# A hybrid streaming encoder step on eight cores: six slots for incoming weight tiles, masks loaded as bf16 pairs, head loads at later items

## The chip, the cores and the metric

The kernel runs as one program on all eight cores of one Trainium2 chip, each core on its own rows of the output. The metric is device microseconds of the slowest core; lower is better. Before the change the median of 3 runs is 574.25 us.

## The reference

One layer of a streaming encoder, for a prompt of 2048 rows and for 32 new rows of a running stream that has 2048 cached rows; width 1024, 8 heads of 64, float32:

```python
h = LayerNorm(x)
xa, B, C, za, q, k, v, f, zb, gates = split(h @ w_in)          # 1024 x 6152
y_a = B * causal_conv3(C * xa) * silu(za)                      # width 512
logf = log_sigmoid(f + b_f)
logits[t, s] = q[t] . k[s] / 8 + sum(logf[s+1 .. t])           # s <= t, else -inf
y_b = softmax(logits) @ v * silu(zb)
mixed = sigmoid(g_a) * (y_a @ w_proj_a) + sigmoid(g_b) * (y_b @ w_proj_b)
y = LayerNorm(ALPHA * h + mixed @ w_out)
```

Outputs are y, k, v, logf and the last conv rows, for prompt and sample.

## The kernel before

**Tiling.** Every core owns 16 query rows of each 128-row block of the prompt (256 rows) and 4 of the 32 sample rows, and computes keys and values of all rows. float32 accuracy comes from splitting each operand in a high and a low part and adding three matmuls (`three`, lines 634 to 636). A weight tile is 128 x 1024 f32, 512 KB. It arrives in a raw slot, ScalarE copies it to the high part (`split_w`, line 996), VectorE subtracts to get the low part (`low_w`, line 1257), and then TensorE can use it and the raw slot is free again. High and low parts have three buffers each.

**Stages.** First eight chunks of 256 rows: load x, normalise, transpose, compute k and v and store them split to DRAM. Then 72 weight tiles, numbered m = 0 to 71. Items m = 0 to 31 (`KINDS`, the item stage) are projections of the core's own rows ("q", "xa", "c", "b", "za", "zb") and products with cached keys ("ck", short ones). After the items 20 to 30 stand pieces of the row maxima of the attention heads 0 and 1 (`EXTRA`; TensorE line 813, VectorE line 1407): TensorE may start a piece only when VectorE has read the one before, as they share a bank, and VectorE reads a piece of item m only after `low_w` of tile m + 3. Then 64 units (8 heads of 8 units, `logits` and `weigh`, lines 848 to 885) of attention, with the gates (m = 32 to 47) and cached values (m = 48 to 55) among them. Last come the output projections and the second LayerNorm.

**What sets the order of transfers.** One queue, SP's, issues nearly all loads and stores in the order of the program (lines 464 to 630), and stands still when its next load has to wait. In the item stage its loop runs over m = 2 to 33: it waits until `low_w` of tile m is done, then issues the load of the tile that takes the same slot (`RAW_NEXT`), and then the load of heads that `beside` puts at that item. There are five slots; the two beyond the ring lie over the value buffers of head 1, so that the loads of values have to follow the last use of these. Tiles 0 to 4 are loaded in the chunk stage; 5, 6 and 7 only after it, with 6 and 7 behind a wait for all stores of k and v. GpSimd issues small transfers of q and of the forget sums from its own queue, and writes ones in the key buffers (line 1766), which the key loads of heads 0 to 2 wait for (`load_km`).

**Masks.** An identity, a query mask and a key mask are needed in bf16. The two masks come in f32 (512 KB and 32 KB) at item 5, into the buffer of head 1's cross keys, and VectorE casts the three at item 9 (lines 1486 to 1488).

Of the kernel before, what the change touches and what calls it, by code (L numbers as in the profile page):

```python
# [23 lines left out]
P = 128  # L24
# [6 lines left out]
H = 8  # L31
# [39 lines left out]

RAWS = RING + 2
RAW_OF = [m % RING for m in range(2 * RING)]
RAW_OF += [(m + RING) % RAWS for m in range(N_W) if 2 * RING + m <= 28]
RAW_OF += [(m + 2) % RING for m in range(len(RAW_OF), N_W)]
RAW_BEFORE = [max((n for n in range(m) if RAW_OF[n] == RAW_OF[m]), default=None) for m in range(N_W)]
# [80 lines left out]
def build(nc, x, ln_in, w_tiles, w_f, b_f, conv_w, cache_logf, ln_out, keep, phantom, halo_keep,  # L157
          halo_state, ident, sum_to, sum_before, query_mask, key_mask, new_mask, block_rows, head_cols, fold,
          y_prompt, y_sample, k_own, v_prompt, v_sample, logf_prompt, logf_sample, conv_prompt, conv_sample):
# [39 lines left out]
    eye = keep_sb("eye", [P, P])  # L199
    eye_b = keep_sb("eye_b", [P, P], BF16)  # L200
    qmask_b = keep_sb("query_mask_b", [P, KT * P], BF16)
    kmask_b = keep_sb("key_mask_b", [P, 2, 2 * RUN], BF16)
    raw = [keep_sb(f"w_raw{i}", [P, KT, P]) for i in range(RING)]
# [120 lines left out]

    raw += [sb(f"w_raw{RING + i}", [P, KT, P], v_at + 4 * NB * HV * x) for i, x in enumerate((1, 3))]

    t_at = probs_at

    def temp(name, shape, dt=F32):
# [17 lines left out]
    SB = 4 * P  # L347
    qmask32 = sb("query_mask32", [P, KT * P], ks_at + 4 * SEQ)
    kmask32 = sb("key_mask32", [P, 2, 2 * RUN], ks_at + 4 * SEQ + 4 * KT * P)

# [27 lines left out]
    first_in = w_in[0:RING] + [sem(f"first_in{i}") for i in range(RING, W_KV)]  # L378
    rows_in, rows_spread, rows_done, eye_in, const_in, late_const_in, mask_in = (
        sem(s) for s in ("rows_in", "rows_spread", "rows_done", "eye_in", "const_in", "late_const_in", "mask_in"))  # L380
    pool_set, set_up, consts_done, brows_done = (
        sem(s) for s in ("pool_set", "set_up", "consts_done", "brows_done"))
    stats_done, aggr_done, var_done, rstd_done, gained, h_done = (
# [81 lines left out]
    def _(sp):  # L465
# [51 lines left out]
        for n in range(5, W_KV):  # L517
            load_w(n)
        load_x(3)
        late = ((tri, sum_to), (before, sum_before), (cw, conv_w), (hstate, halo_state), (keep_s, keep), (phantom_s, phantom),  # L520
                (brows32, block_rows), (nmask, new_mask), (folds, fold), (hkeep, halo_keep.broadcast_to([P, N_HALO])),
                (past_in_rows[:, :].rearrange("p (b h) -> p b h", h=H), cache_logf.rearrange("(b p) h -> p b h", p=P)))
        for c in range(CHUNKS):
            for to, of in late[3 * (c - 1):3 * c] if c else ():
                sp.dma_start(to[:], of).then_inc(late_const_in, 16)
            if 1 <= c <= RING:
                load_w(W_KV + c - 1)
            if 4 <= 2 * c + 4 < TILES:
                load_x(2 * c + 4)
            for what, i in CHUNK_ORDER[c]:  # L530
                if what == "k":
                    store_k(c, i)
                elif what == "v":
                    store_v(i)
                elif i == 2 * c + 2 and 2 * c + 5 < TILES:
                    load_x(2 * c + 5)
                if c == CHUNKS - 1 and what == "k" and i < 2:
                    load_w(W_KV + RING + i)
        sp.dma_start(k_own.rearrange("(j p) t -> p j t", p=P), kown[:, :, :]).then_inc(own_out, 16)

        def load_masks():
            sp.wait_ge(own_done, TILES)
            sp.dma_start(qmask32[:, :], query_mask).then_inc(mask_in, 16)
            sp.dma_start(kmask32[:, :, :], key_mask).then_inc(mask_in, 16)

# [33 lines left out]
        def load_v(h):  # L579
            if h >= 2:  # L580
                sp.wait_ge(pv_done, NG * (h - 1))
            for i in range(2):
                sp.dma_start(vv[i][h % 2][:, :, :].bitcast(F32), vd[i][h]).then_inc(v_in[h % 2], 16)


        beside = {4: lambda: load_new_keys(), 5: lambda: load_masks(), 11: lambda: load_km(0), 14: lambda: load_km(1),
                  16: lambda: load_ks(0), 18: lambda: load_v(0), 22: lambda: load_km(2), 25: lambda: load_ks(1),
                  27: lambda: store_conv(), 29: lambda: load_v(1), 30: lambda: load_new_values()}
        for m in range(2, N_PRE + 2):
            if m in RAW_NEXT:  # L590
                load_w(W_KV + RAW_NEXT[m])
            if m == 2:

                for q in K_ALL + V_ALL:
                    sp.wait_ge(*q)
                sp.wait_ge(own_out, 16)
                load_w(W_KV + 2 * RING)
                load_w(W_KV + 2 * RING + 1)
            if m == 25:

                sp.wait_ge(consts_done, 1)
            if m in beside:
                beside[m]()

        for u in range(UNITS):
            h, g = divmod(u, NG)
            if g == 0 and h:
                if h + 2 < H:
                    load_km(h + 2)
                if h + 1 < H:  # L610
                    load_ks(h + 1)
            if g == 2 and 1 <= h < H - 1:
                load_v(h + 1)
            if u == NG * 6:
                sp.wait_ge(qk_done, NG * 6)
                for i, to in enumerate((out_gain, out_shift)):
                    sp.dma_start(to[:, :], ln_out[i:i + 1, :].broadcast_to([P, D])).then_inc(late_in, 16)
            if u == NG * 7:
                sp.wait_ge(qk_done, NG * 7)
                sp.dma_start(hcols[:, :], head_cols).then_inc(late_in, 16)  # L620
            for m in SPLIT_AT[u]:
                load_w(W_KV + RAW_NEXT[m])
        for m in range(N_IN + 2, N_W - RING):
# [15 lines left out]
    def _(pe):  # L639
# [79 lines left out]
        def sum_f():  # L719

            pe.wait_ge(late_const_in, 176)
# [76 lines left out]
        def max_piece(h, i):  # L798

            u = NM * h + i  # L800
            a, c = MAX_CHUNKS[i]
            if i == 0:
                pe.wait_ge(km_in[h % 3], 32 * (h // 3 + 1))
            if u == 0:
                pe.wait_ge(q_moved, 96 * QT)
                pe.wait_ge(qm_ones, 1)
                pe.wait_ge(consts_done, 1)
# [172 lines left out]
    def _(act):  # L980
# [73 lines left out]
        for c in range(CHUNKS):  # L1054
            for what, i in CHUNK_ORDER[c][1:] if c == 0 else CHUNK_ORDER[c]:
# [6 lines left out]
                else:  # L1062
                    high_h(i)
        act.wait_ge(late_const_in, 176)
        act.activation(brows[:, :], brows32[:, :], ACT.Copy).then_inc(brows_done, 1)
# [30 lines left out]
        def evict(m):  # L1096
# [120 lines left out]
    def _(dve):  # L1217
# [107 lines left out]
        def logf():  # L1325
# [3 lines left out]
            dve.wait_ge(logf_done, 1)  # L1329
            dve.wait_ge(late_const_in, 176)  # L1330
            for rows, cols, x in ((slice(0, P), slice(0, H), 0), (slice(0, DEC), slice(NB * H, TILES * H), 1)):
# [146 lines left out]
        for m in range(N_PRE):  # L1478
# [405 lines left out]
```

## Time and profile before

| | |
|---|---|
| median of 3 runs | 574.25 us (574.16 to 581.33) |
| profiled execution | 575.67 us; span of its slowest core 573.9 us, 1.8 us around it |
| spans of the eight cores | 562.6 to 573.9 us |
| TensorE busy, matmul | 506.6 us (88%) |
| VectorE busy | 349.4 us (61%) |
| ScalarE busy | 222.6 us (39%) |
| GpSimd busy | 106.7 us (19%) |
| moved by DMA | 97.16 MB, mean 169 GB/s |

All times in the rows are us from the start of the span of core 0, the slowest, where no other core is named. TensorE at 88% is an average: the stages differ, and what a change to one stage is worth is read in that stage. The item stage of core 0 goes from about 231 to 348 us.

### The profile page before, as it was taken

Reading aid. Unit: us, or ns where it says so; the run is one execution under the profiler, and the core shown is the slowest. Engines: PE = TensorE matmul, PEld = TensorE weight load, DVE = VectorE, ACT = ScalarE, POOL = GpSimd, SP = SyncE. Lnnn points to the kernel's source line nnn. Section 1 sums busy time; section 2 is a strip of 40 time slices with the busy share of each in tenths; the row PEclk is TensorE's granted clock in tenths of the full one; section 3 lists DMA queues with packets and bytes.
Section 4 is the critical chain, followed back from the end, with each engine's and each line's share of the span. In section 5 each row is a group of like instructions: output and inputs, shape, how many; then the busy total and the mean of one; then the engine's idle time right before and its main releaser. Section 6 shows DMA issues by size and latency. Waiting matters only on the chain.

```text
span 573.9 us, 10186 instructions; the slowest of 8 cores (562.6 to 573.9 us)
## 1 busy us (share of the span) xinstructions
PE 506.6 (88%) x4012; PEld 482.6 (84%) x4012; DVE 349.4 (61%) x685; ACT 222.6 (39%) x441; POOL 106.7 (19%) x184
## 2 busy tenths in 40 slices
PE   6699999999999899998957879998999996779960
PEld 2699999999999899997956878997999885679960
DVE  4776646665556731577655847563766765579663
ACT  4342213223223231444533366444554564735300
POOL 0422322223222300476000000001111110100004
PEclk9799999999999999999997889998999999879995
DMA  7719596986948439899998582579787996425301
GB/s 227 255 37 166 151 145 165 170 136 124 173 113 117 71 66 182 202 302 236 222 274 254 99 256 75 131 210 254 172 247 208 257 218 247 161 74 184 111 1 75
DMA packets 54900, 97.16 MB, mean 169 GB/s; under 512 B 11330, under 2 KB 37242, under 8 KB 53316
## 3 DMA queue, kind: packets, MB, share of 16 engines
q1 hardware_dynamic: 52516, 93.71, 68.0%
q0 software_dynamic: 2336, 2.80, 2.4%
q8 instruction: 32, 0.52, 0.4%
q14 instruction: 16, 0.13, 0.1%
HBM read 74.91 MB, written 19.72 MB: 165 GB/s over the span
## 4 chain that ended last, share of the span: by engine, by line
PE 65%; DMA 12%; DVE 11%; ACT 6%; issue 2%; POOL 1%; SPq 1%; POOLq 1%; ACTq 0%; DVEq 0%
PE bank L634 18%; PE bank L635 17%; PE bank L636 17%; DMA sb_w_raw<-w_tiles 6%; DMA sb_k_main<-d_forget_prompt 4%; PE bank L647 3%; PE bank L813 2%; PE bank L866 2%; DMA d_values_lo<-sb_v_stage_lo 2%; ACT sb_w_hi L996 2%; DVE sb_w_lo L1257 2%; PE bank L867 2%; DVE sb_x L1239 2%; PE bank L686 1%; DVE sb_x L1233 1%
## 5 line engine op out<-in xcount | busy, mean ns | idle before, releaser
L1257 DVE TENSOR_TENSOR sb_w_lo<-sb_w_raw,sb_w_hi 128x1024 fp32r<-128x1024 f32 x72 | 88.1, 1225 | 51.0 <-ACT sb_w_hi L996 50.7
L996 ACT ACTIVATE sb_w_hi<-sb_w_raw 128x1024 fp32r<-128x1024 f32 x72 | 76.1, 1058 | 57.2 <-PE bank L636 34.2
L634 PE MATMUL bank<-sb_own_h_hi,sb_w_hi 128*128 128x260 f32 (+1 forms) x320 | 95.9, 300 | 1.5 <-DVE sb_w_lo L1257 1.5
L635 PE MATMUL bank<-sb_own_h_lo,sb_w_hi 128*128 128x260 f32 (+1 forms) x320 | 94.3, 295 | 0.0
L636 PE MATMUL bank<-sb_own_h_hi,sb_w_lo 128*128 128x260 f32 (+1 forms) x320 | 94.1, 294 | 0.0
L634 PE MATMUL bank<-sb_wv_hi,sb_h_hi 128*128 128x256 f32 (+3 forms) x272 | 80.0, 294 | 1.4 <-DVE sb_h_lo L1264 1.4
L636 PE MATMUL bank<-sb_wv_hi,sb_h_lo 128*128 128x256 f32 (+3 forms) x272 | 78.2, 287 | 0.0
L635 PE MATMUL bank<-sb_wv_lo,sb_h_hi 128*128 128x256 f32 (+3 forms) x272 | 77.9, 287 | 0.0
L634 PE MATMUL bank<-sb_h_hi,sb_wk_hi 128*128 128x256 f32 (+1 forms) x256 | 72.4, 283 | 1.1 <-DVE sb_k_stage_lo L1276 1.1
L635 PE MATMUL bank<-sb_h_lo,sb_wk_hi 128*128 128x256 f32 (+1 forms) x256 | 73.0, 285 | 0.0
L636 PE MATMUL bank<-sb_h_hi,sb_wk_lo 128*128 128x256 f32 (+1 forms) x256 | 72.6, 284 | 0.0
L635 PEld LDWEIGHTS bank<-sb_own_h_lo,sb_w_hi 128*128 128x128 f32 x320 | 63.2, 197 | 1.9
L634 PEld LDWEIGHTS bank<-sb_own_h_hi,sb_w_hi 128*128 128x128 f32 x320 | 63.2, 198 | 1.9 <-DVE sb_w_lo L1257 1.8
L636 PEld LDWEIGHTS bank<-sb_own_h_hi,sb_w_lo 128*128 128x128 f32 x320 | 63.0, 197 | 0.0
L634 PEld LDWEIGHTS bank<-sb_wv_hi,sb_h_hi 128*128 128x128 f32 (+1 forms) x272 | 51.6, 190 | 2.0 <-DVE sb_h_lo L1264 1.8
L635 PEld LDWEIGHTS bank<-sb_wv_lo,sb_h_hi 128*128 128x128 f32 (+1 forms) x272 | 51.5, 189 | 0.2
L636 PEld LDWEIGHTS bank<-sb_wv_hi,sb_h_lo 128*128 128x128 f32 (+1 forms) x272 | 51.3, 189 | 0.2
L634 PEld LDWEIGHTS bank<-sb_h_hi,sb_wk_hi 128*128 128x128 f32 x256 | 48.6, 190 | 1.2 <-issue 1.2
L635 PEld LDWEIGHTS bank<-sb_h_lo,sb_wk_hi 128*128 128x128 f32 x256 | 48.5, 189 | 0.0
L636 PEld LDWEIGHTS bank<-sb_h_hi,sb_wk_lo 128*128 128x128 f32 x256 | 48.1, 188 | 0.0
L1152 ACT ACTIVATE sb_probs_hi<-bank 128x512 fp32r<-128x512 f32 (+3 forms) x64 | 26.2, 409 | 55.4 <-PE bank L869 55.2
L1028 ACT ACTIVATE sb_v_own<-bank 32x256 f32<-32x256 f32 x34 | 12.8, 377 | 89.8 <-PE bank L636 49.4
(244 smaller groups left out, 1145.1 us busy)
## 6 DMA issues: line engine op xcount, KB each, us to landing
sb_w_raw<-w_tiles SPq DMA_DIRECT2D x75, 512.0 KB, 7.6
sb_x<-x SPq DMA_DIRECT2D x16, 512.0 KB, 6.9
d_values_hi<-sb_v_stage_hi SPq DMA_DIRECT2D x8, 528.0 KB, 8.2
d_values_lo<-sb_v_stage_lo SPq DMA_DIRECT2D x8, 528.0 KB, 11.6
sb_values_hi<-d_values_hi SPq DMA_DIRECT2D x8, 528.0 KB, 9.6
sb_values_lo<-d_values_lo SPq DMA_DIRECT2D x8, 528.0 KB, 10.9
sb_k_main<-d_keys_hi SPq DMA_DIRECT2D x8, 512.0 KB
sb_k_cross<-d_keys_hi SPq DMA_DIRECT2D x8, 512.0 KB, 8.5
```

Source lines behind the costliest of these rows:

```text
L634: pe.matmul(out, w[0], x[0], start=first, stop=False)
L635: pe.matmul(out, w[0], x[1], start=False, stop=False)
L636: return pe.matmul(out, w[1], x[0], start=False, stop=last)
L647: last = pe.transpose(turn_bank[half][:, k * P:k * P + r], x_sb[t % 3][0:r, (4 * half + k) * P:(4 * half + k + 1) * P], eye[0:r, 0:r])
L813: pe.matmul(max_bank[:, 0:SB], qm[0:HD + 2, h, a * P:(a + 1) * P], km[h % 3][0:HD + 2, c * SB:(c + 1) * SB], start=True, stop=True).then_i ...
L866: pe.matmul(to, km[h % 3][:, cols], qm[:, h, :], start=(b == 0), stop=False, skip_group_check=True)
L867: pe.matmul(to, ks[h % 2][:, cols], qs[:, h, :], start=False, stop=False, skip_group_check=True)
L996: act.activation(to, of[:, :, :], ACT.Copy).then_inc(w_hi, 1)
L1028: act.activation(vown[t % 2][o, half * ATT // 2:(half + 1) * ATT // 2], of[o], ACT.Copy)
L1152: act.activation(high, logit, ACT.Exp).then_inc(p_hi, 1)
L1239: dve.scalar_tensor_tensor(out=xt[r], in0=xt[r], scalar=rstd[r, b:b + 1], in1=shift[r, :], op0=ALU.mult, op1=ALU.add).then_inc(h_done, 1)
L1257: dve.tensor_tensor(lo, raw_of(n)[0][:, :, :], hi.bitcast(F32), ALU.subtract).then_inc(w_lo, 1)
```

## The change

It sets six raw slots. The three added ones lie over the x tiles of the chunk stage (and over what later holds the gates), so tiles 5, 6 and 7 are loaded in the last chunk, once all x tiles are transposed; the sixth, fifth and fourth slot are left again after tile 37, before the gates are written there. The order of slots:

```diff
-RAWS = RING + 2
-RAW_OF = [m % RING for m in range(2 * RING)]
-RAW_OF += [(m + RING) % RAWS for m in range(N_W) if 2 * RING + m <= 28]
-RAW_OF += [(m + 2) % RING for m in range(len(RAW_OF), N_W)]
+RAWS = 2 * RING
+LAST_SIX = N_PRE + 5
+RAW_OF = [0, 1, 2, 0, 1, 3, 4, 5]
+RAW_OF += [(2, 0, 1, 3, 4, 5)[(m - len(RAW_OF)) % RAWS] for m in range(len(RAW_OF), LAST_SIX + 1)]
+RAW_OF += [(2, 0, 1)[(m - len(RAW_OF)) % RING] for m in range(len(RAW_OF), N_W)]
...
-    raw += [sb(f"w_raw{RING + i}", [P, KT, P], v_at + 4 * NB * HV * x) for i, x in enumerate((1, 3))]
+    raw += [sb(f"w_raw{RING + i}", [P, KT, P], gates_at + 4 * KT * P * (1 + i)) for i in range(RING)]
```

From tile 8 on, the load of tile m + 6 follows `low_w` of tile m; before, it was the load of m + 5. On the SP queue:

```diff
         late = (...
+                (masks_b[:, :].bitcast(F32), masks),
                 (past_in_rows ...
...
                 if c == CHUNKS - 1 and what == "k" and i < 2:
                     load_w(W_KV + RING + i)
+                if c == CHUNKS - 1 and (what, i) in (("k", 1), ("k", 2), ("v", NB)):
+                    sp.wait_ge(turned, 2 * TILES)
+                    load_w(W_KV + 5 + (("k", 1), ("k", 2), ("v", NB)).index((what, i)))
...
-        beside = {4: lambda: load_new_keys(), 5: lambda: load_masks(), 11: lambda: load_km(0), 14: lambda: load_km(1),
-                  16: lambda: load_ks(0), 18: lambda: load_v(0), 22: lambda: load_km(2), 25: lambda: load_ks(1),
-                  27: lambda: store_conv(), 29: lambda: load_v(1), 30: lambda: load_new_values()}
+        beside = {4: lambda: load_new_keys(), 10: lambda: load_km(0), 16: lambda: load_km(1), 20: lambda: load_ks(0),
+                  23: lambda: load_v(0), 27: lambda: store_conv(), 28: lambda: load_km(2)}
...
-                load_w(W_KV + 2 * RING)
-                load_w(W_KV + 2 * RING + 1)
-            if m == 25:
-                sp.wait_ge(consts_done, 1)
...
+            if u == 0:
+                load_ks(1)
-            if g == 2 and 1 <= h < H - 1:
+            if g == 2 and h < H - 1:
                 load_v(h + 1)
+            if u == NG:
+                load_new_values()
```

The identity and both masks come as one input of bf16 pairs seen as f32 (304 KB), loaded in chunk 4 straight to where they are used. On VectorE the three casts go; on ScalarE the eviction of gate 3 waits for `low_w` of tile 37:

```diff
-            if m == 9:
-                dve.wait_ge(mask_in, 32)
-                dve.tensor_copy(eye_b[:, :], eye[:, :])
-                dve.tensor_copy(kmask_b[:, :, :], kmask32[:, :, :])
-                dve.tensor_copy(qmask_b[:, :], qmask32[:, :]).then_inc(consts_done, 1)
...
+                if j == 3:
+                    act.wait_ge(w_lo, W_DVE + LAST_SIX + 1)
```

The waits for the casts go on TensorE and SP too, and the three waits for the late constants count one transfer more (192 for 176).

## Rows read from the trace of the kernel before

**Rows 1.** Cores: span and mean granted TensorE clock of each core.
```profile
core 0: 573.9 us, clock 0.948
...
core 3: 572.8 us, clock 0.939
```

**Rows 2.** TensorE's instructions in order: start, us, what, idle before and releaser.
```profile
271.75 0.47 PE L740 MATMUL bank<-sb_forget_sample_rows,sb_block_rows 16*64 16x256 f32 x1 [2.56 <-DVE sb_w_lo L1257]
...
292.26 0.39 PE L634 MATMUL bank<-sb_own_h_hi,sb_w_hi 128*128 128x260 f32 x1 [1.55 <-DVE sb_w_lo L1257]
...
295.24 0.39 PE L813 MATMUL bank<-sb_k_main,sb_q_main 66*128 66x512 f32 x1
...
303.45 0.79 PE L813 MATMUL bank<-sb_k_main,sb_q_main 66*128 66x512 f32 x1 [6.50 <-DVE sb_piece_max L1407]
```

**Rows 3.** Chain of waits in order of time: start, us, what.
```profile
264.24 1.34 DVE sb_eye_b L1486
265.62 2.30 DVE sb_query_mask_b L1488
...
282.14 16.44 DMA sb_w_raw<-w_tiles
```

**Rows 4.** ScalarE's instructions in order, around item 20's eviction.
```profile
299.56 0.37 ACT L1113 ACTIVATE sb_silu_za<-bank 128x260 f32<-128x260 f32 x1
```

**Rows 5.** Weight tiles' transfers issued in 278 to 300, then at 345.7: issue to landing.
```profile
DMA to landing us min/median/max: 12.3/14.1/16.4
...
DMA to landing us min/median/max: 3.1/3.1/3.1
```

**Rows 6.** Windows: TensorE, weight load, VectorE, ScalarE, GpSimd busy; clock, DMA share, GB/s.
```profile
242.00:278.00 36.00, 33.45 (x248) 32.28 (x248) 27.31 (x58) 15.79 (x21) 20.25 (x31) 0.95 1.03 259
278.00:298.00 20.00, 17.40 (x130) 15.85 (x128) 11.45 (x21) 7.18 (x9) 0.00 (x0) 1.00 1.03 240
```

**Rows 7.** Windows of 4 us behind the gaps, same columns.
```profile
270.00:274.00 4.00, 2.25 (x10) 1.90 (x11) 3.96 (x6) 1.06 (x1) 0.00 (x0) 0.67 1.07 236
274.00:278.00 4.00, 4.00 (x30) 3.72 (x29) 2.40 (x4) 2.16 (x4) 0.00 (x0) 0.90 0.99 199
...
302.00:306.00 4.00, 2.55 (x9) 2.46 (x10) 3.14 (x6) 1.24 (x2) 0.00 (x0) 0.50 1.06 373
306.00:310.00 4.00, 4.00 (x19) 3.67 (x18) 0.92 (x3) 0.32 (x2) 0.00 (x0) 0.63 1.01 224
```

**Rows 8.** Core 3: TensorE's instructions behind the same three gaps.
```profile
270.46 0.33 PE L740 MATMUL bank<-sb_forget_sample_rows,sb_block_rows 16*64 16x256 f32 x1 [1.73 <-DVE sb_w_lo L1257]
...
290.39 0.39 PE L634 MATMUL bank<-sb_own_h_hi,sb_w_hi 128*128 128x260 f32 x1 [0.72 <-DVE sb_w_lo L1257]
...
300.78 0.80 PE L813 MATMUL bank<-sb_k_main,sb_q_main 66*128 66x512 f32 x1 [5.65 <-DVE sb_piece_max L1407]
```

**Rows 9.** Core 3: windows of 4 us behind its gaps, columns as in rows 6.
```profile
272.00:276.00 4.00, 4.00 (x22) 4.00 (x22) 2.83 (x3) 1.42 (x2) 0.00 (x0) 0.59 1.00 255
...
300.00:304.00 4.00, 3.22 (x12) 3.13 (x13) 3.13 (x6) 1.06 (x1) 0.00 (x0) 0.50 1.00 261
304.00:308.00 4.00, 4.00 (x23) 3.58 (x22) 0.26 (x2) 1.10 (x2) 0.00 (x0) 0.75 0.98 260
```

**Rows 10.** GpSimd's instructions in order: the ones for the key buffers.
```profile
261.84 5.53 POOL L1766 MEMSET sb_k_main<- 4x2048 f32 x3
```

**Rows 11.** SP's instructions in order: the load of tile 6, behind the wait for all stores.
```profile
240.32 0.34 SPq L481 DMA_DIRECT2D sb_w_raw<-w_tiles  x1
```

**Rows 12.** ScalarE's instructions in order: the splits of tiles 9 and 17.
```profile
255.60 1.06 ACT L996 ACTIVATE sb_w_hi<-sb_w_raw 128x1024 fp32r<-128x1024 f32 x1 [1.84 <-PE bank L636]
...
279.79 1.06 ACT L996 ACTIVATE sb_w_hi<-sb_w_raw 128x1024 fp32r<-128x1024 f32 x1 [0.77 <-DMA sb_w_raw<-w_tiles]
```

**Rows 13.** TensorE's instructions in order: first logits of units 0 and 8.
```profile
348.11 0.36 PE L866 MATMUL bank<-sb_q_main,sb_k_main 68*128 68x256 f32 x1 [0.57 <-ACT sb_silu_zb L1115]
...
366.07 0.36 PE L866 MATMUL bank<-sb_q_main,sb_k_main 68*128 68x256 f32 x1
```

More of the change, by code:

```diff
@@ L157, in build @@
 def build(nc, x, ln_in, w_tiles, w_f, b_f, conv_w, cache_logf, ln_out, keep, phantom, halo_keep,
-          halo_state, ident, sum_to, sum_before, query_mask, key_mask, new_mask, block_rows, head_cols, fold,
+          halo_state, ident, sum_to, sum_before, masks, new_mask, block_rows, head_cols, fold,
           y_prompt, y_sample, k_own, v_prompt, v_sample, logf_prompt, logf_sample, conv_prompt, conv_sample):
@@ L199, in build @@
     eye = keep_sb("eye", [P, P])
-    eye_b = keep_sb("eye_b", [P, P], BF16)
-    qmask_b = keep_sb("query_mask_b", [P, KT * P], BF16)
-    kmask_b = keep_sb("key_mask_b", [P, 2, 2 * RUN], BF16)
+    masks_b = keep_sb("masks_b", [P, KT * P + P + 4 * RUN], BF16)
+    qmask_b, eye_b = masks_b[:, 0:KT * P], masks_b[:, KT * P:KT * P + P]
+    kmask_b = masks_b[:, KT * P + P:].rearrange("p (b r) -> p b r", b=2)
     raw = [keep_sb(f"w_raw{i}", [P, KT, P]) for i in range(RING)]
@@ L347, in build @@
     SB = 4 * P
-    qmask32 = sb("query_mask32", [P, KT * P], ks_at + 4 * SEQ)
-    kmask32 = sb("key_mask32", [P, 2, 2 * RUN], ks_at + 4 * SEQ + 4 * KT * P)
     vnew = [sb(f"new_values_{x}", [DEC, H, HV], qst_at + 4 * H * HV * i, F32R) for i, x in enumerate(("hi", "lo"))]
@@ L378, in build @@
     first_in = w_in[0:RING] + [sem(f"first_in{i}") for i in range(RING, W_KV)]
[L379 to L382, printed above, removed]
+    rows_in, rows_spread, rows_done, eye_in, const_in, late_const_in = (
+        sem(s) for s in ("rows_in", "rows_spread", "rows_done", "eye_in", "const_in", "late_const_in"))
+    pool_set, set_up, brows_done = (sem(s) for s in ("pool_set", "set_up", "brows_done"))
     stats_done, aggr_done, var_done, rstd_done, gained, h_done = (
@@ L538, in _ @@
                     load_w(W_KV + RING + i)
+                if c == CHUNKS - 1 and (what, i) in (("k", 1), ("k", 2), ("v", NB)):
+                    sp.wait_ge(turned, 2 * TILES)
+                    load_w(W_KV + 5 + (("k", 1), ("k", 2), ("v", NB)).index((what, i)))
         sp.dma_start(k_own.rearrange("(j p) t -> p j t", p=P), kown[:, :, :]).then_inc(own_out, 16)
[L541 to L544, printed above, removed]
         def load_new_keys():
@@ L621, in _ @@
             for m in SPLIT_AT[u]:
-                load_w(W_KV + RAW_NEXT[m])
+                if m in RAW_NEXT:
+                    load_w(W_KV + RAW_NEXT[m])
         for m in range(N_IN + 2, N_W - RING):
@@ L719, in sum_f @@
         def sum_f():
-            pe.wait_ge(late_const_in, 176)
+            pe.wait_ge(late_const_in, 192)
             pe.wait_ge(logf_done, 3)
@@ L806, in max_piece @@
                 pe.wait_ge(qm_ones, 1)
-                pe.wait_ge(consts_done, 1)
                 pe.wait_ge(f_lo, 3)
@@ L1063, in _ @@
                     high_h(i)
-        act.wait_ge(late_const_in, 176)
+        act.wait_ge(late_const_in, 192)
         act.activation(brows[:, :], brows32[:, :], ACT.Copy).then_inc(brows_done, 1)
@@ L1329, in logf @@
             dve.wait_ge(logf_done, 1)
-            dve.wait_ge(late_const_in, 176)
+            dve.wait_ge(late_const_in, 192)
             for rows, cols, x in ((slice(0, P), slice(0, H), 0), (slice(0, DEC), slice(NB * H, TILES * H), 1)):
@@ L1804, in tile, with paired @@
         return m[:, at:at + P].reshape(-1, P, P).transpose(1, 0, 2)
+    def paired(m):
+        return (m.astype(f32).view(np.uint32) >> 16).astype(np.uint16).view(f32)
     xa, b, c, za, q, k, v, f, zb, g = (0, 512, 1024, 1536, 2048, 2560, 3072, 3584, 3592, 4104)
@@ L1838 @@
         sum_before=np.concatenate([np.kron(np.triu(np.ones((NB, NB), f32), 1), np.eye(H, dtype=f32)),
-                                   np.tile(np.eye(H, dtype=f32), (NB, 1))], axis=1), query_mask=query_mask.astype(f32), key_mask=key_mask.astype(f32),
+                                   np.tile(np.eye(H, dtype=f32), (NB, 1))], axis=1),
+        masks=paired(np.concatenate([query_mask, np.eye(P), key_mask.reshape(P, 4 * RUN)], axis=1)),
         new_mask=new_mask.astype(f32), block_rows=np.tile(np.pad(np.repeat(np.eye(H, dtype=f32), SOWN, axis=1), ((0, 0), (0, SROWS))), (2, 1)),
```

## The prediction

> **What bounds the kernel now.** I read the page's slices first: TensorE is full through nearly all of the chunk stage and uneven in the item stage, the one that the change reorders most. The cores come next: the time is that of the slowest, and core 0 and core 3 stand 1.1 us apart, so both have to gain [rows 1]. Then TensorE's own instructions in the item stage, by the idle time ahead of each: core 0 waits 2.56 us before tile 12, 1.55 us before tile 20 and 6.50 us before a piece of the row maxima [rows 2]. The last names VectorE's read of the piece before, but that read stands behind `low_w` of tile 23, and the chain of waits goes on from there to the load of tile 22, which took 16.44 us [rows 3]. Smaller gaps in the stage, behind short "ck" items and the sample's softmax, end on ScalarE and VectorE work that the change leaves alone; I leave them in.
>
> Why the load is that late is seen in the windows: from 242 to 298 us the DMA engines are busy all the time (share 1.03) at 259 and then 240 GB/s [rows 6], and tiles issued from 278 on take 12.3 us at least, 14.1 in the median, where one issued in a quiet moment at 345.7 takes 3.1 [rows 5]. The stage is short of lead, at a transfer rate that just about suffices.
>
> The Trainium skill (DMA: Bandwidth & Descriptors, Anatomy of one DMA) puts one transfer on GpSimd's path at about 2.0 us plus its bytes over 436 GB/s, an estimate of 3.2 us for a tile. The trace agrees in the quiet moment alone; by that figure five slots would already be enough and the change would be worth the casts only, 2.56 us and the 1.1 us of clock behind them.
>
> **The change part by part, on core 0.**
>
> *Casts.* VectorE's casts start at 264.24 and the last, from 265.62, lasts 2.30 us [rows 3]: 3.7 us ahead of the conv work of item 9 and `low_w` of tile 12. Without them that `low_w`, which ended just before TensorE's 271.75, ends at about 268; TensorE came to the wait at 271.75 - 2.56 = 269.2 [rows 2]. The 2.56 us go whole. What is late next there is nothing.
>
> *Tile 20.* The 1.55 us end with a load that came late; with more lead they go.
>
> *Tile 22 and the maxima.* Not all of the 6.50 us is the load's. From the eviction of item 20 (299.56) to the piece that waits (303.45) ScalarE and VectorE need 3.89 us in any case: split and `low_w` of tile 23, a subtraction, the read [rows 4, 2]. Item 20 ended at 295.24 with its first piece behind it. With the load in time the waiting piece would start at 295.24 + 3.9 = 299.1: 4.3 us less, and a gap of 2.2 stays.
>
> *Clock.* After the first and the third gap the granted clock is at or near half, the lower of its levels, 1.2 against 2.4 GHz. In the windows the work lost is 2.25 x 0.33 + 4.00 x 0.10 + 2.55 x 0.50 + 4.00 x 0.37 = 3.9 us [rows 7]. If the gaps go or fall to 2.2, it goes with them.
>
> Sum on core 0: 2.56 + 1.55 + 4.3 + 3.9 = 12.3 us. The same on core 3: 1.73 + 0.72 + (5.65 - 2.2) [rows 8], and 4.00 x 0.41 + 3.22 x 0.50 + 4.00 x 0.25 = 4.2 of clock [rows 9]: 10.1 us. So core 0 would end at 561.6 and core 3 at 562.7; the slowest gains 11.2, not 12.3.
>
> *Do the loads come in time?* Six slots give one item more between issue and use. Tiles 5 to 7 leave the stage (1.57 MB), the masks too (0.56 MB), and km of head 1, ks and v of head 0 stand two, four and five items later; ks and v of head 1 leave for the units. Of what landed ahead of tile 22, three tiles, the masks and ks of head 0 no longer do: 3.2 MB, some 13 us at 240 GB/s [rows 6], where it missed its place by about 6. The tight spot moves ahead: km of head 0 is issued one item earlier, where SP stands until GpSimd's ones end at 261.84 + 5.53 = 267.4 [rows 10], with tile 17 behind it. At 2.2 us a tile (240 GB/s), behind km, tile 17 lands at about 273. Its split stood at 279.79 after 0.77 of waiting for it [rows 12]; with 2.56 and 1.1 us gone it is wanted at 275.4. Tiles 18 to 24 and km of head 1 follow to 273 + 7 x 2.2 + 2.3 = 291. Item 20 then ends at 295.24 - 2.56 - 1.55 - 1.1 = 290 and item 21 some 1.7 us later (303.45 - 6.50 - 295.24) [rows 2], when tile 24 is wanted. So all in time, with nothing to spare. At 3.0 us a tile, the pace at 175 GB/s, tile 23 would land at about 295, 5 us late, and half clock behind that gap would cost 2 more. Residue between 0 and 7 us; I take 1.5, as both windows are nearer to 240.
>
> The Trainium skill (HBM Reference, Specifications) has about 358 GB/s for each core of a pair when both stream. That would be an estimated 1.5 us a tile and no residue, 563.0 us; the measured 240 to 259 GB/s decide here.
>
> *The last chunk.* Three tiles (SP some 0.5 us each, and a wait for transposes that are long done) stand ahead of the last stores of k, v and the core's own keys. These land up to 3 x 2.2 = 6.6 us later. SP's wait for them ends at 240.32 [rows 11], and behind it will stand tile 9 rather than 6: issued at 247 at the latest, and with 5 us for itself and the tile ahead of it landed at 252, wanted at 255.60 [rows 12]. Cost 0, cover 3.6 us; without that cover up to 3 us. TensorE's first items have their tiles in the ring.
>
> *Masks.* 304 KB in chunk 4 put the x tile behind them 1.3 us back; a chunk lasts some 24 us and x is loaded a chunk ahead. Cost 0.
>
> *Head 1 and sample values.* ks of head 1 now follows the load of tile 39, some 2 us before unit 0, and is needed at unit 8, 366.07 - 348.11 = 18 us later [rows 13]. The worst landing in the busy stretch is 16.44 us [rows 3]. v follows 2 to 5 us later and is needed two units later. The sample's new values, put at unit 8, are needed at unit 48. Cost 0; without cover, a us for each us late. The new wait of the eviction of gate 3 (unit 12) is for a `low_w` that stands at unit 9 on VectorE: 0. Behind it ScalarE would hold the exponents, but only if VectorE were three units behind.
>
> Against the profiled execution: 575.67 us with its 573.9 us of span. 11.2 - 1.5 = 9.7 us less gives 566.0. It lies 1.4 us over the median of the runs, so on the median's scale 574.25 - 9.7 = **564.5 us**.
>
> **Rivals.**
>
> *The clock and the small gaps fall too.* Later in the stage stand smaller gaps that the change leaves alone; of gaps of that kind, the first of [rows 2] (2.56 us) cost core 0 1.1 us of clock and core 3's (1.73 us) 1.6 [rows 7, 9]. If the steadier stage spares two such drops, or no residue is left: 574.25 - 11.2 - up to 3, 560 to 563. For it: less idle time ahead of them. Against it: those gaps are untouched.
>
> *Throughput, not lead, is the bound.* The DMA share is 1.03 whether 240 or 259 GB/s are moved [rows 6], and the shorter stage asks for the same tiles in less time. Then waits move to tiles 23 to 26 and bring half clock with them: 5 to 7 us of the 11.2 are given back, 568 to 570. The mask transfer and head 1's loads, which go away for good, speak against it.
>
> *Slower.* ks and v of head 1 land too late. One price: a us of TensorE for each us after unit 8. It has 18 + 2 us from issue to use; to undo the gain the landing has to take 31 us, nearly twice the worst seen, and to be slower by 2% another 11. Place: the first logits of head 1. 576 to 586 if the head loads of units 0 to 2 and tiles 38 to 40 collide there.
>
> *It does not do what it says.* SP issues in order, and a load for a sixth slot that stands behind a waiting head load (km of head 0, conv's store) has no more lead than before. Then only the casts' 2.56 and their 1.1 us of clock go: 570.6.
>
> **From cases to numbers.** Forecast (waits gone but for a small residue, 563 to 567) 0.42; clock and small gaps too, under 563: 0.30; throughput, 567 to 570.6: 0.16; no lead, 570 to 573: 0.07; slower than before: 0.05. A measurement of this kernel can tell about 2% from no change, so faster means under 562.8, which is the border of the forecast's good side: 0.32 in all. Slower by over 2%, above 585.7: 0.02. The rest, 0.66, is within 2%. The range for eight in ten, from the good side with 3 us of clock to throughput as the bound: 559.5 to 571.
>
> **What would show it.** Right: on core 0 no idle time before tile 12 and tile 20, a gap near 2 us before the second maxima piece, full clock in the 12 us behind it, the first logits of unit 0 at about 337 to 339 us, and no load wait on ScalarE's splits over 1 us; ks of head 1 landed well before unit 8. Throughput as the bound: ScalarE's splits wait for tiles 18 to 26, DMA share still at 1.0 until 300. The prediction is wrong if unit 0 starts at 336 to 339 but the end does not follow, or if it starts later than 343.

## The result, and the profile after

The changed kernel takes 567.28 us (median of 4 runs, 565.22 to 569.29). Against the kernel before, timed beside it, the ratio is 0.9872 with a 95% interval of 0.9827 to 0.9916: 1.3% or 7.3 us less. The ratios here and below leave out executions in a slower state of the chip, in which the cores of a die show a lower clock. Forecast were 564.5 us and 9.7 us less; the time lies in the range given, on its slower half.

The spans of four cores, to be read against [rows 1]:

```profile
core 0: 565.8 us, clock 0.950
...
core 3: 557.3 us, clock 0.961
core 4: 563.2 us, clock 0.943
core 5: 565.8 us, clock 0.940
```

Core 0 gained 8.1 us and core 3 gained 15.5, but the slowest are now cores 0 and 5. TensorE's instructions in order on core 0 (start, us, what, idle time before and releaser), at the places of [rows 2], at the three other gaps of over 1 us in the stage and at unit 0 [rows 13]:

```profile
268.76 0.33 PE L736 MATMUL bank<-sb_forget_sample_rows,sb_block_rows 16*64 16x256 f32 x1
...
286.79 0.30 PE L630 MATMUL bank<-sb_own_h_hi,sb_w_hi 128*128 128x260 f32 x1
...
293.57 0.50 PE L808 MATMUL bank<-sb_k_main,sb_q_main 66*128 66x512 f32 x1 [2.16 <-DVE sb_piece_max L1404]
...
302.19 0.50 PE L808 MATMUL bank<-sb_k_main,sb_q_main 66*128 66x512 f32 x1 [1.78 <-DVE sb_piece_max L1401]
...
310.59 0.49 PE L808 MATMUL bank<-sb_k_main,sb_q_main 66*128 66x512 f32 x1 [1.50 <-DVE sb_piece_max L1404]
...
328.88 0.79 PE L808 MATMUL bank<-sb_k_main,sb_q_main 66*128 66x512 f32 x1 [2.71 <-DVE sb_piece_max L1404]
...
340.02 0.35 PE L861 MATMUL bank<-sb_q_main,sb_k_main 68*128 68x256 f32 x1 [0.57 <-ACT sb_silu_zb L1110]
```

No idle time stands before tile 12 (268.76) and tile 20 (286.79), and 2.16 us stand before the second maxima piece, where 6.50 stood. The gaps behind it were there before and are as they were. Unit 0 starts 8.1 us earlier. Windows of the same core (TensorE, weight load, VectorE, ScalarE, GpSimd busy; granted clock, DMA share, GB/s), first the two of [rows 6], then 4 us each behind those gaps:

```profile
242.00:278.00 36.00, 36.00 (x276) 34.78 (x276) 25.19 (x54) 18.14 (x24) 20.30 (x31) 1.00 0.98 254
278.00:298.00 20.00, 17.59 (x119) 16.28 (x118) 15.77 (x28) 8.88 (x12) 0.00 (x0) 0.91 1.03 264
...
292.00:296.00 4.00, 2.43 (x11) 2.39 (x12) 3.94 (x7) 0.99 (x2) 0.00 (x0) 0.76 1.05 186
296.00:300.00 4.00, 4.00 (x24) 3.59 (x24) 0.15 (x2) 1.10 (x2) 0.00 (x0) 0.81 0.96 186
...
312.00:316.00 4.00, 4.00 (x25) 3.55 (x24) 2.94 (x7) 1.69 (x3) 0.73 (x2) 0.50 0.67 72
316.00:320.00 4.00, 4.00 (x27) 3.96 (x27) 3.32 (x6) 1.00 (x2) 0.30 (x1) 0.75 1.07 13
...
328.00:332.00 4.00, 3.12 (x13) 3.03 (x14) 2.65 (x5) 1.53 (x3) 0.00 (x0) 0.53 1.01 346
332.00:336.00 4.00, 4.00 (x29) 3.62 (x27) 0.00 (x0) 1.09 (x2) 0.00 (x0) 0.62 0.44 142
```

TensorE is busy all of 242 to 278, at full clock. The DMA engines are as full as before, and half clock (1.2 of 2.4 GHz) follows the gaps that stayed.

The next table splits every kernel of this study in the same way (e5 is the kernel of e8), each number the mean of the eight cores of one profiled execution. Idle: the time from 240 us to the first logits of unit 0, less TensorE's busy time in it. Clock: TensorE's busy time in that stretch, times the share of the clock that was not granted. Rest: from unit 0 to the end of the span.

| kernel | ratio to before (95%) | idle | clock | unit 0 at | rest |
|---|---|---|---|---|---|
| before | 1 | 16.1 | 6.9 | 344.6 | 223.0 |
| changed | 0.9872 (0.9827 to 0.9916) | 9.6 | 5.3 | 335.9 | 225.6 |
| e1 masks only | 0.9957 (0.9928 to 0.9986) | 15.7 | 5.8 | 343.4 | 222.0 |
| e2 five slots | 0.9862 (0.9815 to 0.9908) | 10.7 | 4.6 | 337.3 | 224.7 |
| e3 heads early | 0.9931 (0.9906 to 0.9956) | 15.1 | 5.8 | 342.3 | 221.2 |
| e4 no early tiles | 0.9861 (0.9835 to 0.9888) | 10.2 | 5.4 | 337.3 | 223.5 |
| e7 heads only | 0.9864 (0.9828 to 0.9900) | 12.7 | 5.8 | 340.0 | 223.2 |
| e6 read first, on before | 0.9894 (0.9855 to 0.9934) | 12.7 | 4.3 | 339.1 | 223.4 |
| e8 read first, on changed | 0.9676 (0.9639 to 0.9713) | 2.6 | 0.4 | 323.8 | 223.1 |
| e9 read first, heads only | 0.9732 (0.9681 to 0.9783) | 5.7 | 2.4 | 330.1 | 221.7 |
| e10 read first, five slots | 0.9720 (0.9694 to 0.9745) | 4.7 | 3.0 | 329.2 | 223.0 |
| e11 read first, late maxima | 0.9628 (0.9567 to 0.9689) | 3.2 | 0.4 | 325.6 | 220.9 |

So the change took 6.5 us of idle time and 1.6 of clock out of the item stage, unit 0 came 8.7 us earlier in the mean, and 2.6 us were given back behind it (1.0 in idle time, 1.9 in clock). The column of the rest spreads from 220.9 to 225.6 us, although the kernels differ little there. Each number is of one execution, and the cores of one kernel differ among themselves by more than a us (e2: 9.8 to 12.0 us of idle time), so a difference of a us in the mean tells little.

### The profile page after: what moved, and what is told of

Its sections match the earlier page's. It is cut to its first block, busy times and chain, and to the rows that moved or that the text cites. A ratio compares the mean times of both kernels' runs of the same rounds, so it can differ in the third digit from the quotient of the medians.

```text
span 565.8 us, 10184 instructions; the slowest of 8 cores (556.8 to 565.8 us)
## 1 busy us (share of the span) xinstructions
PE 507.8 (90%) x4012; PEld 483.9 (86%) x4012; DVE 345.5 (61%) x682; ACT 222.0 (39%) x441; POOL 108.7 (19%) x184
## 4 chain that ended last, share of the span: by engine, by line
PE 64%; DMA 11%; DVE 10%; ACT 5%; POOL 4%; issue 2%; SPq 1%; POOLq 1%; ACTq 0%; DVEq 0%
PE bank L630 17%; PE bank L631 17%; PE bank L632 17%; DMA sb_w_raw<-w_tiles 5%; PE bank L808 3%; PE bank L861 2%; PE bank L643 2%; DMA sb_k_main<-d_forget_prompt 2%; PE bank L862 2%; DMA d_values_lo<-sb_v_stage_lo 2%; ACT sb_w_hi L991 2%; DVE sb_w_lo L1254 2%; DVE sb_x L1236 2%; PE bank L682 1%; POOL sb_k_main L1758 1%
```

## The experiments

Four runs take the change apart.

**e1: the masks alone.**

```diff
+                (masks_b[:, :].bitcast(F32), masks),
...
-            if m == 9:
-                dve.wait_ge(mask_in, 32)
-                dve.tensor_copy(eye_b[:, :], eye[:, :])
-                dve.tensor_copy(kmask_b[:, :, :], kmask32[:, :, :])
-                dve.tensor_copy(qmask_b[:, :], qmask32[:, :]).then_inc(consts_done, 1)
```

> The kernel before with one part of the change alone: the masks arrive as bf16 pairs in chunk 4 and VectorE's three casts at item 9 are gone; five slots and the old order of the loads stay. Theory (each part takes the gap that the prediction gave it): TensorE's 2.56 us ahead of tile 12 on core 0 go, the waits ahead of tile 20 and of the second maxima piece stay or grow a little, since TensorE now asks 2.6 us earlier for tiles that land no earlier; idle time of the item stage on core 0 about 16 to 18.6 us where before has 18.62, and 570.5 to 574 us in all. Rival A (bytes are the bound): 0.56 MB less in the busy stretch let tiles 17 to 24 land about 2.2 us earlier, the wait ahead of tile 20 goes too and the maxima gap falls by 2 us or more; idle 12 to 14 us, 567 to 570 us. Rival B (the casts are the whole of it): the maxima gap falls to about 2.2 us as in the changed kernel, idle near 10.2.

The three places on core 0, and the last one on core 3:

```profile
267.93 0.33 PE L730 MATMUL bank<-sb_forget_sample_rows,sb_block_rows 16*64 16x256 f32 x1 [0.64 <-DVE sb_w_lo L1246]
...
295.23 0.80 PE L802 MATMUL bank<-sb_k_main,sb_q_main 66*128 66x512 f32 x1 [5.15 <-DVE sb_piece_max L1396]
...
298.47 0.79 PE L802 MATMUL bank<-sb_k_main,sb_q_main 66*128 66x512 f32 x1 [7.02 <-DVE sb_piece_max L1396]
```

On core 0 the gap ahead of tile 12 falls from 2.56 to 0.64 us, as the casts' step says. The wait ahead of tile 20 goes there too and the maxima gap falls to 5.15, so core 0's idle time comes to 13.0 us, in rival A's band and not the theory's. On core 3 the maxima gap grows from 5.65 [rows 8] to 7.02 us: TensorE is there earlier, the tile is not. In the mean of the cores only 0.4 us of idle time is gained, and 0.43% of the time (about 571.8 us). So the theory holds for the time and the mean; that 0.56 MB fewer in the busy stretch would free the later tiles on every core (rival A) falls.

**e2: five slots instead of six.**

```diff
-RAWS = 2 * RING
+RAWS = RING + 2
...
-                if c == CHUNKS - 1 and (what, i) in (("k", 1), ("k", 2), ("v", NB)):
+                if c == CHUNKS - 1 and (what, i) in (("k", 1), ("k", 2)):
```

> The changed kernel with five slots for raw weight tiles instead of six (two tiles instead of three are loaded early in the last chunk); masks and head loads as in the change. Theory (lead, that is slots, took the load gaps away): each tile is issued one item (some 2 us) later, tiles 20 to 23 are late again, and a wait of 2 to 5 us on loads stands ahead of tiles 20 to 24; item-stage idle on core 0 about 12 to 15 us against 10.18 in the changed kernel, and 569 to 572 us. Rival A (the later head loads and the masks did it, slots do not matter): no new gap, idle 10.2 to 10.7, the same time as the changed kernel within 0.5%: 565 to 569.

**e4: tiles 5 to 7 loaded after the chunk stage, six slots.**

```diff
-                if c == CHUNKS - 1 and (what, i) in (("k", 1), ("k", 2), ("v", NB)):
-                    sp.wait_ge(turned, 2 * TILES)
-                    load_w(W_KV + 5 + (("k", 1), ("k", 2), ("v", NB)).index((what, i)))
...
+            if m == 2:
+                sp.wait_ge(turned, 2 * TILES)
+                sp.wait_ge(w_lo, W_DVE + 3)
+                load_w(W_KV + 5)
...
                 sp.wait_ge(own_out, 16)
+                for n in range(6, 9):
+                    load_w(W_KV + n)
```

> The changed kernel without the three loads in the last chunk: tiles 5 to 8 are issued once the stores of the chunk stage are done, as before; six slots, masks and head loads as in the change. Theory (tiles 5 to 7 in the chunk's stretch were worth their 1.57 MB in the busy one): tiles 6 to 9 land 5 to 7 us later, and a wait of 1 to 4 us appears ahead of tiles 6 to 12, by TensorE's order there; from tile 17 on the queue of loads has caught up or not: idle on core 0 11 to 15 us, 568 to 572. Rival A (the stretch has slack at its beginning): no wait over 0.5 us, idle 10.2 to 10.7, 565 to 569, and the stores of k and v end up to 6 us earlier without effect.

The second maxima piece of e2 and then of e4, core 0:

```profile
292.05 0.50 PE L808 MATMUL bank<-sb_k_main,sb_q_main 66*128 66x512 f32 x1 [2.14 <-DVE sb_piece_max L1404]
```

```profile
292.45 0.69 PE L811 MATMUL bank<-sb_k_main,sb_q_main 66*128 66x512 f32 x1 [2.15 <-DVE sb_piece_max L1407]
```

Both keep the whole gain in time (0.9862 and 0.9861 against 0.9872); rival A holds in both. My theory fell twice: neither the sixth slot nor the early tiles carry the gain. What they spare, 0.6 to 1.1 us of idle time and 1.4 us at unit 0 in the mean, does not show in the time.

**e3: head loads at their old items, all else as changed.** (km and ks are the two buffers of a head's keys, v that of its values.)

```diff
-        beside = {4: lambda: load_new_keys(), 10: lambda: load_km(0), 16: lambda: load_km(1), 20: lambda: load_ks(0),
-                  23: lambda: load_v(0), 27: lambda: store_conv(), 28: lambda: load_km(2)}
+        beside = {4: lambda: load_new_keys(), 11: lambda: load_km(0), 14: lambda: load_km(1), 16: lambda: load_ks(0),
+                  18: lambda: load_v(0), 22: lambda: load_km(2), 25: lambda: load_ks(1), 27: lambda: store_conv(),
+                  29: lambda: load_v(1), 30: lambda: load_new_values()}
```

> The changed kernel with the head loads back at the items where they stood before (km 11, 14, 22; ks 16, 25; v 18, 29; new values 30); six slots and the masks as in the change. Theory (what stands ahead of a tile in the DMA engines decides): some 1.6 MB of ks and v of head 0 stand ahead of tiles 18 to 24 again, at 2.2 us for each 0.52 MB up to 7 us later landings, of which one more slot gives 2 us back; waits on loads of 1 to 5 us return ahead of tiles 20 to 24, idle on core 0 11 to 15 us, 568 to 572 us. Rival A (the sixth slot alone suffices): idle 10.2 to 10.7 us and 565 to 569. Rival B (throughput is the bound): as the theory, but the last tiles (26 to 30) wait as well, with ks of head 1 among them, 570 to 574.

The second maxima piece on core 0, then two pieces of the chain of waits that leads to it (start, us, what):

```profile
297.85 0.80 PE L805 MATMUL bank<-sb_k_main,sb_q_main 66*128 66x512 f32 x1 [8.29 <-DVE sb_piece_max L1401]
```

```profile
275.28 0.60 SPq L573
...
275.92 18.53 DMA sb_w_raw<-w_tiles
```

Here about half of the gain goes (0.9931 against 0.9872), and on core 0 the maxima gap is back: 8.29 us with six slots, masks and early tiles all in place. The chain names the cause: SP issues ks of head 0 (L573) and right behind it tile 23, which takes 18.53 us. (With six slots it is tile 23 that stands behind ks; in the kernel before it was tile 22.) The theory's direction holds, its size was too small on core 0 (15.8 us of idle time where it had 11 to 15), and rival A (the slot alone) falls. So does rival B: no split of tiles 26 to 30 waits for a load on any core. What is left, 0.7% and 2.3 us at unit 0 in the mean, is what slot, masks and early tiles gave together without the head loads.

**e7: the head loads alone, on the kernel before.** (The inverse of e3's edit, with five slots, f32 masks and casts.)

> The kernel before with the head loads alone moved to their later items; five slots, f32 masks and VectorE's casts as they were. Theory (the head loads were what stood ahead of tiles 20 to 23; slots and early tiles give nothing here): the 2.56 us ahead of tile 12 stay, the 1.55 us ahead of tile 20 go, the maxima gap falls from 6.50 to about 2.15 us: idle on core 0 12.5 to 13.2 us, 567.5 to 571 us. Rival A (a part of the gain needs the masks out of the stretch, too): maxima gap 3 to 5 us, idle 14 to 16, 570 to 573. Rival B (each part takes its own share, none suffices): the gap stays over 5 us, 572 to 575.

Tile 12's place and the second maxima piece on core 0:

```profile
270.62 0.33 PE L743 MATMUL bank<-sb_forget_sample_rows,sb_block_rows 16*64 16x256 f32 x1 [3.07 <-DVE sb_w_lo L1260]
...
295.49 0.50 PE L816 MATMUL bank<-sb_k_main,sb_q_main 66*128 66x512 f32 x1 [2.14 <-DVE sb_piece_max L1410]
```

The casts' gap stays, the maxima gap falls to the same 2.14, and the time is that of the whole change: 0.9864, about 566.4 us, a little under the theory's 567.5 to 571. So the order of a few loads on one queue is enough for the gain, as far as the time can tell. The traces see a difference: unit 0 comes 4.6 us earlier in the mean, against 8.7 in the changed kernel, and the idle time is 3.1 us longer than there, on core 0 by the casts' gap.

Which load it was is read from the order and was not tried alone. Of the moved ones only ks of head 0 (1.05 MB) changes sides with the late tile: it is issued ahead of tile 22 in the kernel before and of tile 23 in e3, behind them in e7 and in the changed kernel. km of head 1 is issued ahead of that tile in all four. The amount fits in part: at 255 GB/s (e3's own rate in 278 to 298) 1.05 MB are 4.1 us, and the gaps of e3 and the changed kernel differ by 8.29 - 2.16 = 6.1 us. Bytes alone do not cover the step from the kernel before to e7 either, as tile 22 lands at 298.6 there and at 289.4 here. From 280 to 290, while ks was on its way in the kernel before, core 0's DMA engines were as busy as in e7 and moved a third less (windows as above, before and then e7):

```profile
280.00:290.00 10.00, 10.00 (x77) 9.40 (x76) 7.02 (x16) 3.93 (x6) 0.00 (x0) 1.00 1.06 204
...
280.00:290.00 10.00, 10.00 (x77) 9.39 (x77) 9.19 (x18) 5.40 (x7) 0.00 (x0) 1.00 1.03 305
```

Why the rate differs was not tried. What a slot does instead is seen in the landing times of the tiles issued in 278 to 300 on core 0, in e2 with five slots and then in the changed kernel with six:

```profile
DMA to landing us min/median/max: 5.4/7.8/9.5
```

```profile
DMA to landing us min/median/max: 11.0/13.0/15.5
```

A tile that is issued earlier into engines that are busy all the time waits there rather than on SP.

**e5 and e8: VectorE reads the maxima first.** The gaps that stay end on the read of a piece, which stands behind `low_w` of a later tile. One order is turned:

```diff
+            for what in EXTRA.get(m - 1, []):
+                if what[0] == "max":
+                    read_max(what[1], what[2])
...
             low_w(W_KV + m + 2)
...
-                elif what[0] == "max":
-                    read_max(what[1], what[2])
```

> The changed kernel with one order turned round on VectorE: in an item that follows a piece of the row maxima, the read of that piece comes before low_w of the tile two items on instead of behind it. Theory (the gaps that stay, 2.15, 1.78, 1.49, 0.69 and 2.71 us on core 0, end on that read, and the half clock of 17.0 us in three spells follows them): all five gaps fall to under 0.5 us each, idle time of the item stage on core 0 falls from 10.18 to 1.5 to 4 us, the spells at half clock go or shrink to one, and the first logits of unit 0 come 8 to 15 us earlier: 552 to 559 us. Rival A (the gaps go, the clock does not follow them): 6 to 8 us less, 559 to 562, with spells at half clock as long as before at other places. Rival B (low_w only swaps places): the tile two items on comes late instead, gaps of the same sum stand ahead of the items' first matmuls, 565 to 569.

> The kernel with the turned read order once more, as the yardstick for the runs beside it and for a profile in which no core is held back: item-stage idle 2 to 4 us on every core, first logits of unit 0 at 322 to 330 us, hardly any half clock between 260 and 345 us, 0.960 to 0.967 of the time before (about 553 us).

Both are the same kernel. The ratio is 0.9634 (0.9593 to 0.9676) in the first and 0.9676 in the second: faster than both kernels, 3.2 to 3.7% under the one before. The gaps at the second and a later maxima piece of core 0, its whole stage in one window, and the same window on core 1 (e8):

```profile
300.32 0.49 PE L808 MATMUL bank<-sb_k_main,sb_q_main 66*128 66x512 f32 x1 [0.36 <-DVE sb_piece_max L1404]
...
310.17 0.50 PE L808 MATMUL bank<-sb_k_main,sb_q_main 66*128 66x512 f32 x1 [0.82 <-DVE sb_piece_max L1404]
```

```profile
250.00:325.00 75.00, 72.94 (x560) 68.22 (x559) 59.25 (x113) 43.02 (x58) 13.93 (x20) 1.00 0.94 255
...
250.00:325.00 75.00, 69.94 (x516) 65.61 (x514) 57.18 (x107) 37.92 (x49) 14.98 (x22) 0.98 0.94 239
```

Theory holds, rivals A and B fall: on core 0 the idle time is 2.1 us and the clock is full from 250 to 325; in the mean 7.1 us of idle time and 4.8 of clock are gone. On the seven cores whose gaps in the stage all stay under 0.9 us no half clock comes; core 1, with gaps of 1.81 and 1.17 us, has two spells of it. The slowest core is now core 1 (556.5 us, core 0 543.2). Its ScalarE shows why:

```profile
304.56 1.06 ACT L991 ACTIVATE sb_w_hi<-sb_w_raw 128x1024 fp32r<-128x1024 f32 x1 [5.59 <-DMA sb_w_raw<-w_tiles]
...
317.07 1.06 ACT L991 ACTIVATE sb_w_hi<-sb_w_raw 128x1024 fp32r<-128x1024 f32 x1 [3.37 <-DMA sb_w_raw<-w_tiles]
```

The loads are the bound again, on the core where they land last (the tile issued there at 295.94 took 21.1 us). The "2 to 4 us on every core" of the expectation missed that, and 0.9676 lies just above its 0.967.

**e6: the same order on the kernel before.**

> The kernel before with that turned order alone: five slots, casts and head loads as they were. Theory (the maxima gap of 6.50 us is 4.3 of late load and 2.2 of order): the late load stays, so that gap moves ahead of the item of tile 22 or 23 and holds about 4 us, the 2.56 and 1.55 us ahead of tiles 12 and 20 stay, the smaller gaps behind it go (6.7 us by their sum): idle on core 0 from 18.62 to 8 to 11 us, 562 to 568 us. Rival A (the read waits behind nothing but the order): the 6.50 us go whole, idle 5 to 6, 556 to 561. Rival B (late loads take back what the order gives, each gap that goes makes the next tile late): idle 14 to 18, 570 to 574.

```profile
300.42 0.79 PE L813 MATMUL bank<-sb_k_main,sb_q_main 66*128 66x512 f32 x1 [4.44 <-DVE sb_piece_max L1407]
```

Of [rows 2]'s 6.50 us, 4.44 stay on core 0: the late load, which the prediction had put at 4.3. The order took the rest, and most of the small gaps behind it. Theory holds in the main (idle on core 0 11.7, a little over its 8 to 11; the time, about 568.2 us, at the end of its 562 to 568). Order alone gives 1.1%, head loads alone 1.4%, both (e9) 2.7%: within intervals of 0.3 to 0.5% they add.

**e9 and e10: what slot and masks are worth once the order is turned.** e9 is the kernel before with the edits of e7 and e6; e10 is e8 with the edit of e2.

> The kernel before with two things alone: the head loads at their later items, and the read of the maxima ahead of low_w. No sixth slot, no early tiles, f32 masks and casts as before. Theory (slots, early tiles and masks gave at most 1 to 3 us while the order held TensorE back; with the order turned the loads are asked for 9 us earlier and lead is short again): the 2.56 us ahead of tile 12 stay, and waits of 2 to 5 us on loads of tiles 20 to 24 come back; idle 6 to 9 us against 3.4 in the mean of the cores, 558 to 563 us. Rival A (only the casts' 2.56 us and their clock remain): idle 5.5 to 6, 556 to 558. Rival B (slots are worth nothing, the casts are covered): within 0.4% of the kernel beside it, 552 to 556.

> The whole change with the turned read order, but five slots instead of six. Theory (the sixth slot pays once the order no longer hides late loads): waits of 1 to 4 us on loads ahead of tiles 20 to 26, idle 5 to 8 us, 556 to 560 us. Rival A (the sixth slot is worth nothing here either): idle 3 to 4 and the same time as the kernel with six slots within 0.4%, 551 to 556.

Tile 12's place on core 3 in e9, then a maxima piece on core 3 in e10:

```profile
270.81 0.33 PE L743 MATMUL bank<-sb_forget_sample_rows,sb_block_rows 16*64 16x256 f32 x1 [2.07 <-DVE sb_w_lo L1260]
```

```profile
307.72 0.50 PE L808 MATMUL bank<-sb_k_main,sb_q_main 66*128 66x512 f32 x1 [2.84 <-DVE sb_piece_max L1404]
```

Idle time and lost clock are 5.1 us (e9) and 4.7 us (e10) above e8's in the mean; in e9 2.07 us of it on core 3 are the casts' gap, in e10 ScalarE waited 3.96 us for a tile ahead of the gap shown. So by the traces the slot, and early tiles and masks, begin to pay here. The time does not settle it (about 558.9 and 558.2 us): the intervals overlap e8's, and for e9 theory and rival A are not told apart.

**e11: maxima of heads 2 to 7 one unit later, on e8.**

```diff
-        MAX_AT[NG * (_h - 2) + 3 + _i] = [(_h, _i)]
-NEG_AT = {2: 1} | {NG * (h - 1) + 1: h for h in range(2, H)}
+        MAX_AT[NG * (_h - 2) + 4 + _i] = [(_h, _i)]
+NEG_AT = {2: 1} | {NG * (h - 1) + 2: h for h in range(2, H)}
```

> The changed kernel with the turned read order, and the row maxima of heads 2 to 7 each one unit later in the attention stage (their first piece at unit 8(h-2)+4, the offset two units into the next head). Theory (the gaps of 1 to 2.5 us ahead of the first maxima piece of heads 4 and 6 are a load that lands 1 to 2.5 us late, and half clock follows them): one unit, some 2.4 us, covers them; 2 to 4 us of idle time and one or two drops of the clock go, 548 to 551 us. Rival A (the wait moves: km lands later or the offset row comes late at unit 8h): 1 to 3 us reappear at unit 16, 32 or 48, 552 to 556. Rival B (the clock drops where it likes): idle goes, time within 0.4% of the kernel beside it.

The first maxima piece of head 4 on core 0, in e8 and then in e11:

```profile
366.28 0.50 PE L808 MATMUL bank<-sb_k_main,sb_q_main 66*128 66x512 f32 x1 [1.55 <-DMA sb_k_main<-d_forget_prompt]
```

```profile
370.92 0.48 PE L808 MATMUL bank<-sb_k_main,sb_q_main 66*128 66x512 f32 x1
```

The wait is gone and the rest of the kernel takes 2.2 us less in the mean (220.9 against 223.1). That this is the edit's work is not shown: e3 and e9, without it, have 221.2 and 221.7. The ratio of 0.9628 is the lowest of the study, but its interval takes in the 0.9676 and 0.9634 of e8's kernel, and the 548 to 551 us of the theory were not reached.

## Why the prediction was right, and where it missed

**The waits were right in size.** Core 0's idle time in the stage fell by 8.2 us, where 2.56 + 1.55 + 4.3 = 8.4 were forecast; core 3's by 5.7, where 1.73 + 0.72 + 3.45 = 5.9 were. The remaining gap of 2.2 came out at 2.16.

**Their cause was put too widely.** The step "Do the loads come in time?" counted slot, early tiles, masks and head loads as one gain in lead. e7 shows that the head loads alone give the whole gain in time (0.9864), and e2 and e4 that the slot or the early tiles can go without a loss in time; e3's 0.7% shows that the other parts give some of it when the head loads stay, so the parts cover the same waits. The sentence that decided was the one on the bytes ahead of tile 22, and of its 3.2 MB it was, by the order of issue, the 1.05 MB of ks of head 0.

**"What is late next there is nothing" (the casts)** held only beside the later head loads. With the masks alone, e1, the tiles behind were late and took most of the gain back in the mean of the cores, though not on core 0.

**The clock is the step that failed.** 3.9 us were to come back on core 0 and 4.2 on core 3. By the sums of the table, taken for single cores, core 0 lost 7.7 us before and 8.2 after, and core 3 went from 7.7 to 5.1. The half clock behind the casts and the 10 us spell of it at the large gap went, but one spell came behind the 2.16 that stayed, and longer ones behind the 1.50 and 2.71, which had been in the trace of before. The step took "the gaps fall to 2.2" for "the clock stays full"; no row said that 2.2 us are harmless, and [rows 9] showed a drop behind 1.73. e8 shows the other side: without the gaps the clock stayed full. The measured 567.28 us stand 2.8 above the forecast and 0.3 inside the band kept for throughput as the bound, but not by that mechanism: no split of tiles 18 to 26 waited for a load on any core. That the miss is no larger is in part luck, as the residue was taken too large.

**The residue** of 1.5 us for late loads came out at 0.3 on core 0: tile 24 landed at 291.5 (forecast 291) and nothing waited for it. Tile 17 landed at 276.8 instead of 273 and held ScalarE up, more than the 1 us that I named as the limit:

```profile
276.83 1.06 ACT L991 ACTIVATE sb_w_hi<-sb_w_raw 128x1024 fp32r<-128x1024 f32 x1 [1.71 <-DMA sb_w_raw<-w_tiles]
```

TensorE waited 0.26 us for that tile, so the sign was drawn too tight. Core 0: 8.2 - 0.5 is 7.7 of the 8.1 us by which unit 0 comes earlier, 1 us behind the 337 to 339 named.

**The slowest core.** The sum was made on cores 0 and 3, as if the same cores decided afterwards. Core 0 has the same rest in both (225.8 us). Core 3's gain was larger than forecast, and part of it is no work of the change: in the kernel before its clock loss behind unit 0 was 13.2 us, here 5.2. In its place cores 4 and 5 ran part of the last stage at a granted clock of 0.81:

```profile
505.00:545.00 40.00, 38.80 (x288) 37.70 (x287) 25.32 (x44) 11.13 (x13) 0.00 (x0) 0.81 0.29 93
...
505.00:545.00 40.00, 39.42 (x297) 38.99 (x296) 26.53 (x46) 12.08 (x15) 0.00 (x0) 0.81 0.35 106
...
505.00:545.00 40.00, 36.39 (x302) 35.45 (x301) 29.36 (x58) 11.56 (x14) 0.00 (x0) 0.99 0.31 105
```

These are cores 4, 5 and 6. At 0.81, some 39 us of work lose 39 x 0.19 = 7.4 us, and core 5, 5 us ahead of core 0 at unit 0, ended level with it. The mean span fell by 6.1 us (567.6 to 561.5), the slowest core's by 8.1 in the profiled executions.

**The costs put at nothing** were nothing where a row shows them. The chunk stage ended no later (the first sum of the item stage stands at 234.78 us, 235.14 before). Tile 9 was issued at 245.9 and landed at 251.5 (247 and 252 forecast). ks of head 1 was issued at 337.9, its two halves took at most this long:

```profile
DMA to landing us min/median/max: 5.8/6.8/7.7
```

and unit 8 began at 357.96, 17.9 us behind unit 0 (18 forecast). The rival on the slow side never came near, at 31 us of landing. Throughput as the bound, the second rival, is nearest to what e8 then showed on core 1. One of the chances cannot stand: faster than 562.8 us was given 0.32, more than the 0.30 for under 563.

## What to carry to other kernels

When the DMA engines are busy all the time, price a load by the bytes that are issued ahead of it and will be needed later than it; move those behind, and a deeper buffer can wait. The bytes over the mean rate gave too little here, 4.1 of 6.1 us. For a gap that "remains", look at which instruction the releasing one stands behind on its engine: a read that frees a bank belongs ahead of work for two items later, and on top of the change that one move gave more (about 2%) than the change itself. Book clock behind a gap as won only if the gap goes altogether, and sum on every core, as the slowest one changes.

## What the runs showed of the hardware that was not expected

**A gap brings half clock in one run and none in the next.** e2 has on core 0 gaps of 2.14, 1.77, 1.48, 1.33 and 2.09 us and no drop at all, where core 3 of the changed kernel has 2.15, 1.78, 1.50, 1.33 and 2.06 and lost 5.1 us. This is the stretch in e2:

```profile
292.00:332.00 40.00, 32.47 (x247) 29.71 (x248) 26.94 (x51) 17.99 (x25) 1.03 (x2) 1.00 0.86 211
```

So the price of such a gap has two ends, nothing and a few us; its length alone did not tell which.

**0.81 on two cores of a die.** The rows of cores 4 and 5 show a clock between the two levels while core 6, on the same die, has 0.99; in the kernel before it was cores 2 and 3, and in the traces of the eleven experiments none. What brings it was not tried. The Trainium skill (TensorE: Matmul & The Clock Gate, Part 1) describes a current limiter that takes a whole die to 13/16 once three of its cores run dense matmuls. The figure agrees with 0.81. In the traces the whole die does not fall with them; one execution of e9 that was not traced has all four cores of one die at a mean of 0.80 to 0.81 and the other four at 0.96 to 0.97.
